# A mixture-of-experts step: the least-chosen expert visited last, with 64 places

## The edit

The least-chosen of experts 1 to 7 changes places with expert 7 and so is visited last, with 64 places (two groups of 32). VectorE works out the order and the new rows of tokens; SyncE's seven visits are written out and read the expert's number. A row load brings 128 rows into 128 partitions, not 96 into 96, and none is made behind the last visit. A second round runs if the largest count is over 96 or the least of experts 1 to 7 is over 64.

```diff
+C_LAST = 64
+GROUPS = [TG] * (NE - 1) + [C_LAST // 32]
+TL = GROUPS[NE - 1]
@@ SyncE
             def load_rows(i):
-                sp.dma_start(x_row, y_scr[bass.ds(i * C, C), :]).then_inc(x_row_in, 16)
+                sp.dma_start(x_row, y_scr[bass.ds(i * C, P), :]).then_inc(x_row_in, 16)
...
-            def expert(e, i):
+            def expert_of(v):
+                return sp.value_load(visit_expert[0:1, v:v + 1], min_val=0, max_val=NE - 1)
+            def visit(v, i):
+                e = expert_of(v)
                 for t in range(EP):
-                    if t == X_AT:
+                    if t == X_AT and v < NE - 1:
                         sp.wait_ge(xe_ok, i + 1)
                         load_rows(i + 2)
                     reused(i, t)
                     load_piece(e, t)
-            with sp.Fori(1, NE) as e:
-                expert(e, e)
+            sp.wait_ge(order_ok, 1)
+            for v in range(1, NE):
+                visit(v, v)
...
+            sp.dma_start(no_rows, ins["consts"][0:1, 0:4]).then_inc(x_row_in, 16)
@@ VectorE, routing
-            V.tensor_scalar(rowf, ixf[:, :, 0:2].rearrange("p t w -> p w t"), float(C), float(C), ALU.mult, ALU.add)
...
+            V.tensor_reduce(rounds_f[:, 3:4], rk[:, 3, 1:NE], AX.X, ALU.min)
+            frees(V.tensor_copy(counts, rk[:, 3, :]), ("rk", 0))
...
+            V.tensor_scalar(rounds_f[:, 4:5], rounds_f[:, 3:4], float(C_LAST), 1.0, ALU.is_gt, ALU.add)
...
+            def order_of_visits():
+                link(V.scalar_tensor_tensor(out=visit_8, in0=counts, scalar=rounds_f[:, 3:4], in1=cc("exp8"),
+                                            op0=ALU.is_equal, op1=ALU.mult))
+                link(V.reduce_max(to_last[:, 0:1], visit_8, AX.X))
+                swapped(visit_expert, cc("exp8"), visit_8).then_inc(order_ok, 1)
+            def rows_of_tokens():
+                link(swapped(visit_of, ixf[:, :, 0:2].rearrange("p t w -> p w t"), vt))
...
             dve.wait_ge(rows_in, 96)
+            order_of_visits()
...
             i.then_inc(xe_ok, 1)
+            rows_of_tokens()
             for t in range(3):
                 normed_rows(t)
@@ the visits: groups of the visit in place of TG, on ScalarE, VectorE and TensorE
-                    b = moe_bank(e - 1, 4)
+                    b, m = moe_bank(e - 1, 4), GROUPS[e - 1]
...
-                        A.activation(act_g, ps[:, b:b + TG, 0:GW], ACT.Silu).then_inc(gate_ok, 1)
+                        A.activation(act_g[:, 0:m], ps[:, b:b + m, 0:GW], ACT.Silu).then_inc(gate_ok, 1)
...
-                            for g in range(TG):
+                            for g in range(GROUPS[e]):
                                 for c in range(4):
                                     i = mm(ps[32 * c:32 * c + 32, b + g, 0:GW], xe[:, k, 32 * g:32 * g + 32],
                                            w[:, GW * c:GW * c + GW], k == 0, k == KD - 1)
@@ the selection at the end
-            for t in range(TG - 1):
+            for t in range(TL - 1):
                 select(0, t, y_hi)
                 select(0, t, y_lo)
```

More of the change, by code:

```diff
@@ L462, in hybrid_step @@
         gfin = cst[:, CONST["dmask"][0]:CONST["dmask"][1]]
-        x_row = g_row[0:C]
+        x_row = g_row
         xe = part(xe_mem, 0, KD, C)
@@ L492, in hybrid_step @@
         y_lo = part(ring_lo[MOE_SLOT[2]], TG * 512, TG, 512)
-        rounds_f = part(earena, RB + 28, 3)
+        rounds_f = part(earena, RB + 26, 5)
         nri = earena[:, RB + 32:RB + 33].bitcast(I32)
@@ L504, in hybrid_step @@
         rowi = earena[:, RB + 360:RB + 366].bitcast(U32).rearrange("p (a b) -> p a b", a=2)
+        counts = part(earena, RB + 452, 8)
+        visit_8 = part(earena, RB + 460, 8)
+        visit_of = part(earena, RB + 500, 2, 3)
+        to_last = part(earena, RB + 506, 2)
+        visit_expert = earena[:, RB + 470:RB + 478].bitcast(I32)
+        no_rows = earena[0:1, RB + 478:RB + 482]
         red3 = part(earena, RB + 484, 3)
@@ L598, in hybrid_step @@
         last_ok = sem("last_visit_known")
+        order_ok = sem("order_of_experts_ready")
         last_pos_ok = sem("last_positions_ready")
@@ L855, in _ @@
                 with sp.Fori(1, rounds) as r:
-                    with sp.Fori(0, NE) as e:
-                        expert(e, r * NE + e)
+                    sp.wait_ge(xe_ok, r * NE)
+                    load_rows(r * NE + 1)
+                    for v in range(NE):
+                        visit(v, r * NE + v)
+            sp.dma_start(no_rows, ins["consts"][0:1, 0:4]).then_inc(x_row_in, 16)
             sp.wait_ge(last_ok, 1)
@@ L1280, in _ @@
                     act.wait_ge(y_store, i * 32 + 32)
-                    b = moe_bank(e - 1, 4)
+                    b, m = moe_bank(e - 1, 4), GROUPS[e - 1]
                     for q in range(2):
-                        A.copy(y_out[64 * q:64 * q + 32], ps[64 * q + 32:64 * q + 64, b:b + TG, :]).then_inc(y_half_ok, 1)
+                        A.copy(y_out[64 * q:64 * q + 32, 0:m], ps[64 * q + 32:64 * q + 64, b:b + m, :]).then_inc(y_half_ok, 1)
                     act.wait_ge(y_ok, i * 2 + 2)
-                    rows = y_scr[bass.ds(i * C, C), :].rearrange("(t s) n -> s t n", t=TG)
+                    rows = y_scr[bass.ds(i * C, 32 * m), :].rearrange("(t s) n -> s t n", t=m)
                     for q in range(2):
-                        act.dma_start(rows[:, :, 512 * q:512 * q + 512], y_out[64 * q:64 * q + 32]).then_inc(y_store, 16)
+                        act.dma_start(rows[:, :, 512 * q:512 * q + 512], y_out[64 * q:64 * q + 32, 0:m]).then_inc(y_store, 16)
                     for h in range(2):
@@ L1290, in _ @@
                         act.wait_ge(turn_ok, i * 2 + (h + 1))
-                        b = moe_bank(e, 2 * h)
-                        A.activation(act_g, ps[:, b:b + TG, 0:GW], ACT.Silu).then_inc(gate_ok, 1)
+                        b, m = moe_bank(e, 2 * h), GROUPS[e]
+                        A.activation(act_g[:, 0:m], ps[:, b:b + m, 0:GW], ACT.Silu).then_inc(gate_ok, 1)
             A.activation(red3[:, 0:1], eps_n, ACT.Sqrt)
-            for t in range(TG):
-                if t < TG - 1:
-                    act.wait_ge(last_y_full, rounds * (TG - 1) + t)
+            for t in range(TL):
+                if t < TL - 1:
+                    act.wait_ge(last_y_full, rounds * (TL - 1) + (t + 3 - TL))
                 else:
@@ L1819, in _ @@
             V.tensor_tensor(r1, rk[:, 0:3, :].unsqueeze(1).to_broadcast([P, 2, 3, 8]), oab, ALU.mult)
-            frees(V.reduce_max(rounds_f[:, 0:1], rk[:, 3, :], AX.X), ("rk", 0))
+            V.reduce_max(rounds_f[:, 0:1], rk[:, 3, :], AX.X)
+            V.tensor_reduce(rounds_f[:, 3:4], rk[:, 3, 1:NE], AX.X, ALU.min)
+            frees(V.tensor_copy(counts, rk[:, 3, :]), ("rk", 0))
             freed(dve, ("rk", 0))
@@ L1823, in _ @@
             V.tensor_scalar(rounds_f[:, 2:3], rounds_f[:, 0:1], float(2 * C), None, ALU.is_gt)
+            V.tensor_scalar(rounds_f[:, 4:5], rounds_f[:, 3:4], float(C_LAST), 1.0, ALU.is_gt, ALU.add)
             link(V.reduce_sum(va, r1, AX.X))
-            V.tensor_tensor(nri, rounds_f[:, 1:2], rounds_f[:, 2:3], ALU.add).then_inc(route_ok, 1)
+            V.scalar_tensor_tensor(out=nri, in0=rounds_f[:, 1:2], scalar=rounds_f[:, 4:5], in1=rounds_f[:, 2:3],
+                                   op0=ALU.max, op1=ALU.add).then_inc(route_ok, 1)
             for signal in (mult_ok, turn_ok, last_sel_ok):
@@ L1828, in _ @@
             V.tensor_tensor(top2, m8[:, :, 0:2], m8[:, :, 0:1].to_broadcast([P, 3, 2]), ALU.subtract).then_inc(e_in, 1)
[L1829 to L1833, removed]
@@ L1834, in _ @@
-            link(V.tensor_tensor(last_row[:, 0:1], rounds_f[:, 1:2], rounds_f[:, 2:3], ALU.add))
-            V.tensor_scalar(last_visit, last_row[:, 0:1], float(NE), -1.0, ALU.mult, ALU.add).then_inc(last_ok, 1)
+            link(V.scalar_tensor_tensor(out=last_row[:, 0:1], in0=rounds_f[:, 1:2], scalar=rounds_f[:, 4:5],
+                                        in1=rounds_f[:, 2:3], op0=ALU.max, op1=ALU.add))
+            V.tensor_scalar(last_visit, last_row[:, 0:1], float(NE), -1.0, ALU.mult, ALU.add).then_inc(last_ok, 1)
@@ new lines, in swapped @@
+            def swapped(out, e, scratch_):
+                V.tensor_scalar(scratch_, e, float(NE - 1), None, ALU.is_equal)
+                link(V.tensor_scalar(to_last[:, 1:2], to_last[:, 0:1], -1.0, float(NE - 1), ALU.mult, ALU.add))
+                link(V.scalar_tensor_tensor(out=scratch_, in0=e, scalar=to_last[:, 0:1], in1=scratch_,
+                                            op0=ALU.is_equal, op1=ALU.subtract))
+                return V.scalar_tensor_tensor(out=out, in0=scratch_, scalar=to_last[:, 1:2], in1=e,
+                                              op0=ALU.mult, op1=ALU.add)
@@ new lines, in order_of_visits @@
+            def order_of_visits():
[5 more added lines that the diff above has]
```

(43 more changed lines are left out.)

## The program it belongs to

```python
def moe_swiglu(h, router, wg, wu, wd):           # 8 experts, D 1024, hidden 3584
    probs = softmax(h @ router)
    vals, idx = top_k(probs, 2)                  # 2 experts for each token
    vals = vals / sum(vals)
    for e in range(8):
        out += combine[..., e] * (silu(h @ wg[e]) * (h @ wu[e])) @ wd[e]
    return out
# the output is rmsnorm(x + out, final_norm_g), with the states of both layers
```

## Where the time went without the edit

| what | value |
|---|---|
| median of three runs | 1566.99 us |
| the profiled execution's own time, as its span | 1562.2 us |
| PE busy | 1544.5 us, 99% |
| DVE / ACT / POOL busy | 649.1 / 406.8 / 87.6 us |
| DMA moved | 514.97 MB, mean 330 GB/s |
| the chain that ended last | PE 93%, DVE 2%, ACT 1%, issue 1% |

### Its profile

One profiled execution on the slowest core, in us unless ns is written; L12 is line 12 of the kernel. 1 busy time (PEld: TensorE's weight loads), 2 busy tenths in 40 slices (PEclk: granted clock), 3 DMA queues, 4 the chain that ended last, 5 costly groups with the idle time before them and its releaser, 6 DMA issues.

```text
span 1562.2 us, 32511 instructions
## 1 busy us (share of the span) xinstructions
PE 1544.5 (99%) x14516; PEld 913.4 (58%) x14516; DVE 649.1 (42%) x1015; ACT 406.8 (26%) x613; POOL 87.6 (6%) x118
## 2 busy tenths in 40 slices
PE   9999999999999999999999999999999999999998
PEld 8887889999999999853333333333333333333332
DVE  7666777666656795541301201312012012013125
ACT  4444666544455556420010010000000100100001
POOL 1122211000000021010000000000000000000001
PEclk9999999999999999999999999999999999999999
DMA  9677786688656455679999999999999999999993
GB/s 375 213 283 270 271 294 215 205 270 261 228 186 216 163 176 190 253 284 416 426 422 407 419 394 429 424 393 429 419 400 427 416 403 425 404 423 414 399 429 115
DMA packets 136747, 514.97 MB, mean 330 GB/s; under 512 B 6492, under 2 KB 58916, under 8 KB 128292
## 3 DMA queue, kind: packets, MB, share of 16 engines
q1 hardware_dynamic: 116420, 448.98, 73.3%
q0 software_dynamic: 15968, 57.97, 10.1%
q10 hardware_dynamic: 4224, 5.97, 1.1%
HBM read 472.43 MB, written 40.47 MB: 328 GB/s over the span
## 4 chain that ended last, share of the span: by engine, by line
PE 93%; DVE 2%; ACT 1%; issue 1%; ACTq 0%; DVEq 0%
PE ps L1962 91%; PE ps L2175 1%; DVE ring L1433 0%; ACT ring_low_parts L999 0%; PE ps L2302 0%; DVE expert_arena L1929 0%; DVE ring_low_parts L1383 0%; ACT arena L1176 0%; DVE arena L1723 0%; PE ps L2423 0%; ACT ring L1210 0%; PE ps L2096 0%; PE ps L2317 0%; DVE normed_high L1768 0%; DVE ring L1707 0%
## 5 line engine op out<-in xcount | busy, mean ns | idle before, releaser
L1962 PE MATMUL ps<-ring,expert_x_turned 128*32 128x448 f32 x5376 | 508.1, 539 | 0.2 <-DVE expert_x_turned L1846 0.2
L1962 PEld LDWEIGHTS ps<-ring,expert_x_turned 128*32 128x32 f32 x5376 | 173.9, 110 | 331.6 <-issue 331.6
L1962 PE MATMUL ps<-ring,expert_hidden_turned 128*32 128x512 f32 x2496 | 269.3, 592 | 0.0
L1962 PE MATMUL ps<-normed_high,ring_low_parts 128*128 128x264 f32 x1344 | 267.1, 290 | 0.4 <-DVE normed_low L1367 0.4
L1383 DVE TENSOR_TENSOR ring_low_parts<-ring,ring_low_parts 128x1024 fp32r<-128x1024 f32 (+3 forms) x184 | 209.1, 1142 | 84.1 <-ACT ring_low_parts L999 83.8
L999 ACT CAST ring_low_parts<-ring 128x1024 fp32r<-128x1024 f32 (+3 forms) x184 | 180.8, 983 | 223.5 <-PE ps L1962 216.4
L1890 DVE TENSOR_TENSOR expert_arena<-expert_arena,ps 128x1344 f32<-128x1344 f32 x16 | 24.9, 1554 | 500.4 <-PE ps L1962 500.4
L1962 PEld LDWEIGHTS ps<-normed_high,ring_low_parts 128*128 128x128 f32 x1344 | 214.8, 188 | 5.4 <-issue 4.2
L1962 PEld LDWEIGHTS ps<-ring,expert_hidden_turned 128*32 128x32 f32 x2496 | 80.6, 110 | 186.3 <-issue 186.3
L1962 PE MATMUL ps<-normed_low,ring_low_parts 128*128 128x264 f32 x640 | 159.4, 284 | 0.0
L1962 PE MATMUL ps<-h_parts,ring_low_parts 128*128 128x264 f32 x1056 | 129.6, 285 | 0.0
(11 more groups left out here) (276 smaller groups left out, 1159.0 us busy)
## 6 DMA issues: line engine op xcount, KB each, us to landing
ring<-in_moe_w_gate SPq DMA_DIRECT2D x64, 1792.0 KB, 13.3
ring<-in_moe_w_down SPq DMA_DIRECT2D x48, 2048.0 KB, 16.2
ring<-in_moe_w_up SPq DMA_DIRECT2D x48, 1792.0 KB, 14.4
expert_piece_slot<-in_moe_w_up SPq DMA_DIRECT2D x16, 1792.0 KB, 14.8
ring<-in_ret_w_in SPq DMA_DIRECT2D x8, 2048.0 KB, 10.9
ring<-in_state_retention POOLq DMA_DIRECT2D x32, 512.0 KB, 6.9
out_ret_s<-ring POOLq DMA_DIRECT2D x32, 512.0 KB, 4.1
ring<-in_hg_w_in SPq DMA_DIRECT2D x8, 2048.0 KB, 7.9
```

The costliest lines, as they stand in the source:

```text
L1962: return nc.tensor.matmul(out, lhsT, rhs, start=first, stop=last)
```

## Forecast, written ahead of the run

TensorE set the end before, with DMA close; after the change DMA's weight stream sets it. Savings of 18 (stage end) + 1.5 (selection) - 0.3 (VectorE) make 19 us, so 1548 us, range 1541 to 1554.

## On the chip

Faster: a run takes 0.87% less time than it did.

| | before | after |
|---|---|---|
| median of four runs | 1566.9 us | 1553.51 us (1552.88 to 1553.87) |
| profiled span | 1562.2 us | 1552.0 us |
| PE busy | 1544.5 us | 1512.5 us |

The ratio of the times is 0.9913, with a 95% interval of 0.9901 to 0.9925: the change saves 13.4 us. The forecast was 1548 us, a saving of 19. Against 1564.4 us the difference is 12.4 us.

The account below looks back on a forecast made before the run.

Parts of the forecast that it names:

- the 36 us which TensorE has less to do: Last visit of the expert stage: matmuls fall by a third, 108.2 us become 72.1, so TensorE alone would save 36 us.
- The weights' end: Last visit: from piece 7's issue near 1441.9, 34.9 MB still to land at 430 GB/s, 81 us, until 1523.
- The step that failed: End of the expert stage: six gathers start near 1509, not 1526.2, and push the last weights back some 6 us, to 1529.
- the end of the last matmuls: Last visit: with the last pieces' matmuls, about 2.5 us, the sums end near 1532, not 1550: 18 us saved.
- Its upper end: Top of the range: weights at 415 GB/s with the clock falling in TensorE's new waits, 1554 us.
- Selection: Behind the last expert matmuls: a third of the 4.48 us of selection goes, 1.5 us saved.
- The small operations on VectorE: Ahead of the expert stage: some 15 operations of 0.1 to 0.2 us, mostly inside a 1.25 us wait, costing about 0.3 us.
- the larger row loads: Expert stage: 0.13 MB more each, fitting into the room between 414 and 430 GB/s.
- The way to slower: Second round if the least chosen of experts 1 to 7 had over 64 tokens: adds 865 us, about 2430; very unlikely.

## Looking back

### Why the prediction was right in direction and high by 5.5 us in the saving

Forecast were 1548 us and a saving of 19; measured, 1553.5 us and 13.4 us (ratio 0.9913, interval 0.9901 to 0.9925).

**The main cause of the gain** is the third group of 32 places that the last visit no longer has: with 96 places there and all else changed the kernel took 1567.06 us, ratio 1.0005 to the kernel before. The last visit, to the end of its matmuls, went from 108.2 to 84.7 us: it gave 23.5 us, and 11.1 were lost again behind it. That the 36 us which TensorE has less to do would not all be gained, because the weights become the limit, was forecast and holds: TensorE waits 10.7 us for weights in the last visit (8.5, 1.1 and 1.1), while the DMA engines are busy for 0.98 to 1.04 of each stretch from 1480 to 1520, at 415 to 439 GB/s. The weights' end was worked out as 81 us behind the issue of the last visit's piece 7, from 34.9 MB at 430 GB/s, and the last piece landed 81.6 us behind it (1444.09 to 1525.7). That it fits so well is in part luck: 33.5 MB were moved in that time, at a mean of 411 GB/s, and the two errors cancel.

**The step that failed** is the one on the gathers. The prediction moved the start of the six gathers of results from 1526.2 to near 1509, let them run among the weights and push the weights to 1529, and left the end as long as before, less 1.5 us. They started at 1523.98. Their release is a small copy on SyncE's queue. In the kernel before it was issued at 1524.79, 10.6 us after the last weights, and the gathers began 1.4 us later. In the changed kernel it was issued at 1505.54, about as early as forecast, but weights issued up to 1495.07 still lay ahead of it in the queue, and it was through only after 18.4 us. Before, a start at 1526.2 cost nothing: TensorE had 24 us of matmuls left. Now, at 1523.98, it had 4.8. So the weights were not pushed back, and the end of the last matmuls, forecast near 1532, was 1528.75; but from there to the end of the span it took 23.3 us and not 10.7. By the forecast's own terms: 3.3 us better at the end of the matmuls, 12.6 us worse behind it, 9.3 us in all. The measured miss is smaller, 5.5 us, because the profile that the forecast was built on was a short execution: its span lay 4.7 us under the median of before, the changed kernel's 1.5 us under its own. Some 2 us of the difference is the stall at the start of the stage, told of below.

That the time still lies in the range of 1541 to 1554 us is luck. Its upper end was reckoned from weights at 415 GB/s and a falling clock of TensorE; in fact the weights ended as forecast, the granted clock was 1.00 in every stretch from 1440 to 1530, and the time was lost behind the last matmul of the experts, where the forecast saw none to lose.

The change itself added a second strand, of which the prediction says nothing: the last visit makes no row load, and a marker in its place stands in SyncE's queue behind the last weights. VectorE waits for it until 1523.36, then turns old rows for 7.8 us ahead of the gathers' additions. With the row load put back alone the kernel took 1553.46 us, nothing saved, since the additions then waited for the gathers. With the gathers' markers moved to ScalarE's queue alone, 1556.24 us, since VectorE then waited for the row marker. With both it took 1548.91 us. And with gathers and additions left out, on top of the row load put back, 1542.12 us, which puts the price of the gathers and their additions, as late as they come, at 11.3 us. The forecast of 1548 us was in effect that of the kernel with both edits, where the gathers do run among the weights. There they delayed the landing of the last weights by 4.1 us (86.3 us behind the issue of piece 7, against 82.2 with the row load alone put back) and the end of the matmuls by 3.1, where 6 had been forecast; and the selection still waited 3.3 us, which had not.

The Trainium skill ("DMA: Bandwidth & Descriptors", "Queues, rings and completion order") says that each DMA engine takes the descriptors of one queue's ring in order and goes round between the queues that have work. By that rule a marker waits for the weights that lie ahead of it in its own ring, and one on another queue does not. The traces agree: 18.4 us from the second marker's issue to the first gather on SyncE's queue behind the weights, 5.2 us on ScalarE's.

**Selection.** A third fewer matmuls were to save 1.5 us of 4.48. They took 0.80 and 4.21 us, no less than before: TensorE had waited 4.4 and 5.9 us before them, and the granted clock was 0.50 from 1535 to 1540, which is 1.2 GHz. Where the selection came without a wait, in the kernel without gathers, it took 3.55 us, 0.9 less, at a granted clock of 1.00 up to 1530.

**The start.** The small operations on VectorE, forecast at 0.3 us, and the larger row loads, forecast at nothing, are together within the interval of the kernel with 96 places in the last visit and all else as changed, 0.9996 to 1.0015. Near 695 TensorE stalled for some 2 us in the changed kernel's profile and not in the first one of before; a second profile of before has the stall too, at 692.

**The way to slower**, a second round because even the least-chosen expert has more than 64 tokens, did not come: there is one round.

### What to carry to other kernels

When one engine's work in a last stage shrinks, ask what that work was hiding: list each thing that must be done before the end, what releases it, and how much of the long engine's work remained at that time. A small copy used as a signal can cost as much as the backlog of its queue (here 18 to 22 us, against 1.4 on the same queue when it had run nearly dry); put it on a queue that is empty at that time. And where two late strands end together, edit both before judging either: here one alone gave nothing, the other alone cost 2.7 us, and the pair saved about 4.

### What the runs showed of the hardware that was not expected

- A copy of 4 numbers, issued at 1501.20 behind the last weights, was waited for until 1523.36: 22.1 us. With more slots free the weights are issued earlier and each takes longer to land, 30.2 us at the median of the down pieces of the last visit against 18.6 us in the kernel before, while the mean rate from 1480 to 1520 is 429 GB/s against 430 before. The deeper queue gave no bandwidth here, only a longer wait for what came behind.
- Gathers of 2.2 MB in rows of 4 KB, run among weights on another queue, delayed the landing of the last weights by 3.5 us (81.6 to 85.1 us behind the issue of piece 7, gathers' markers moved alone) and 4.1 us (82.2 to 86.3, row load back in both), less than the 5 us that 2.2 MB take at 430 GB/s. The comparisons are of one profile each.
- TensorE lost some 2 us in one place near 692 to 696, while the rows of tokens were being scattered, in the profiles of seven executions out of eight, with no wait that the profile names. Its cause is open.
